# Banded attention heads: plain transposes, row factors spread by a product of ones, interleaved score halves, and a new deal of gate products

### What does this kernel compute?

```python
def sliding_window_attention(q, k, v, sinks):
    ...
    s = jnp.einsum('bnqhgd,bnkhd->bnhgqk', qb, kc).astype(jnp.float32) * (HEAD_DIM ** -0.5)
    ...
    s = jnp.where(mask[None, :, None, None], s, -jnp.inf)
    ...
    p = jax.nn.softmax(jnp.concatenate([s, sink_b], axis=-1), axis=-1)[..., :-1]
    o = jnp.einsum('bnhgqk,bnkhd->bnqhgd', p.astype(v.dtype), vc)
    return o.reshape(B, S, SWA_Q_W)

def diff_attention(q, k, v, lam):
    ...
    def block(i):
        ...
        p = jax.nn.softmax(jnp.where(causal, s, -jnp.inf), axis=-1)
        a = p[:, :, 0] - lam * p[:, :, 1]
        return jnp.einsum('bhqk,bkhe->bqhe', a.astype(v.dtype), v)
...
mixed = jax.nn.sigmoid(ga) * ya + jax.nn.sigmoid(gb) * yb
x = x + mixed @ w_o[l]
```

### What does the change do?

A banded unit is now turned by plain transposes, unnormalised, and its halves are turned in two calls with the iteration's gate matmuls between them. The product of a matrix of ones with the diagonal matrices spreads the reciprocals of the row sums over bank 4, just ahead of the unit's product with V. ScalarE copies that bank to SBUF (`take_rows`, after the exponentials of the running unit). VectorE multiplies the unit's output by it while taking it out of PSUM (`divide`), where ScalarE copied it before. The next unit's turn waits for `take_rows`. The scores of a differential unit wait for both halves of the previous exponentials and alternate between the halves for each 512 keys. In the iteration after the next to a banded unit the gate matmuls come ahead of the turn, and they are dealt anew, 64 in all as before.

```diff
--- before.py
+++ after.py
@@ -37,7 +37,7 @@
 UNITS = [(kind, i, j) for i in range(NT) for kind, j in [("swa", 0)] + [("diff", j) for j in range(4)]]
 NU = len(UNITS)
 AHEAD = 4
-FILLS = [2] * 15 + [2, 2, 2, 1, 1] * 2 + [2, 2, 1, 1, 1] + [2, 1, 1, 1, 1] + [1, 1, 1, 1, 1]
+FILLS = [4, 4, 3, 3, 2] + [3, 3, 2, 2, 2] + [2] * 5 + [2, 2, 2, 1, 1] + [1, 1, 2, 1, 1] + [1] * 5 + [1, 1, 1, 1, 0] + [1, 1, 1, 0, 0]
 
 
 def shape_constants():
@@ -173,7 +173,8 @@
         ring = [reg_ka[:, 0:1024], reg_ka[:, 1024:2048], reg_g[:, 0:1024], reg_g[:, 1024:2048]]
         pT_s = [early[:, c * 1024:(c + 1) * 1024] for c in range(2)]
         diag = [early[:, 2048 + c * 512:2048 + (c + 1) * 512].rearrange("p (j q) -> p j q", j=4) for c in range(2)]
-        junk_q = early[:, 3072:3072 + P]
+        junk_q, ones = early[:, 3072:3072 + P], early[:, 3200:3200 + HD]
+        rows = early[:, 3328:3840]
         sg = [[early[:, (2 * b + c) * 512:(2 * b + c + 1) * 512] for c in range(2)] for b in range(2)]
 
 
@@ -188,6 +189,7 @@
         rope_ready, rope_turned, qk_stored = sem("rope_ready"), sem("rope_turned"), sem("qk_stored")
         lam_dot, lam_exp = sem("lam_dot"), sem("lam_exp")
         score_ready, max_ready, exp_ready = sem("score_ready"), sem("max_ready"), sem("exp_ready")
+        ones_ready, rows_done, rows_taken, swa_taken = sem("ones_ready"), sem("rows_done"), sem("rows_taken"), sem("swa_taken")
         sinks_ready, r_ready, diag_ready = sem("sinks_ready"), sem("r_ready"), sem("diag_ready")
         mix_ready, low_turned, high_turned = sem("mix_ready"), sem("low_turned"), sem("high_turned")
         pT_act, pT_dve = sem("pT_act"), sem("pT_dve")
@@ -281,14 +283,15 @@
                 sp.dma_start(x2[:, t, :], x_d[t]).then_inc(x_back[t], 16)
         @block.gpsimd
         def _(pool):
+            pool.wait_ge(proj_taken, NPROJ)
+            pool.memset(ones, 1.0).then_inc(ones_ready, 1)
             for u in range(NU):
                 kind, i, j = UNITS[u]
                 if kind == "swa":
                     pool.wait_ge(r_ready, i + 1)
                     if i:
 
-                        pool.wait_ge(low_turned, low_turns(u))
-                        pool.wait_ge(high_turned, high_turns(u))
+                        pool.wait_ge(pv_ready, UNITS.index(("swa", i - 1, 0)) + 1)
                     for c in range(2):
                         pool.tensor_tensor(diag[c], ident.unsqueeze(1).to_broadcast([P, 4, P]),
                                            r8[:, 4 * c:4 * c + 4].unsqueeze(2).to_broadcast([P, 4, P]), ALU.mult).then_inc(diag_ready, 1)
@@ -368,14 +371,18 @@
 
             def finish(u):
                 kind, i, j = UNITS[u]
+                if kind == "swa":
+                    return
                 act.wait_ge(pv_ready, u + 1)
-                if kind == "swa":
-                    act.activation(qaT[:, :, i * P:(i + 1) * P], bank[6][:, :].rearrange("p (j q) -> p j q", j=4),
-                                   ACT.Copy).then_inc(o_taken, 1)
-                    return
                 r = rinv[:, 2 * (u % 4):2 * (u % 4) + 1]
                 act.activation(junk_q, bank[6][:, 0:P], ACT.Square, scale=r, accum_out=ssb[:, 4 * i + j:4 * i + j + 1])
                 act.activation(obn[:, i, j, :], bank[6][:, 0:P], ACT.Copy, scale=r).then_inc(o_taken, 1)
+            def take_rows(i):
+                act.wait_ge(rows_done, i + 1)
+                if i:
+                    act.wait_ge(swa_taken, i)
+                act.activation(rows, bank[4], ACT.Copy).then_inc(rows_taken, 1)
+
             def take_fill(g):
                 d, half = divmod(g, 2)
                 act.wait_ge(fill_done, g + 1)
@@ -387,6 +394,8 @@
                     take_fill(filled[u - 1])
                 if u < NU:
                     exps(u)
+                if u >= 2 and UNITS[u - 2][0] == "swa":
+                    take_rows(UNITS[u - 2][1])
                 if 1 <= u <= NU:
                     store_p(u - 1)
                 if u >= 2:
@@ -554,11 +563,19 @@
                     if u >= 2:
                         dve.wait_ge(pv_ready, u - 1)
                     dve.tensor_copy(pT[u % 2][:, 512:n], bank[5][:, 0:n - 512]).then_inc(pT_dve, 1)
+            def divide(u):
+                kind, i, j = UNITS[u]
+                dve.wait_ge(pv_ready, u + 1)
+                dve.wait_ge(rows_taken, i + 1)
+                dve.tensor_tensor(qaT[:, :, i * P:(i + 1) * P], bank[6][:, :].rearrange("p (j q) -> p j q", j=4),
+                                  rows.rearrange("p (j q) -> p j q", j=4), ALU.mult).then_inc(swa_taken, 1)
             for u in range(NU + 1):
                 if 1 <= u <= NU:
                     mix(u - 1)
                 if u < NU:
                     maxima(u)
+                if u >= 2 and UNITS[u - 2][0] == "swa":
+                    divide(u - 2)
                 if 1 <= u <= NU:
                     store_p(u - 1)
             dve.wait_ge(subln_rms, 1)
@@ -648,33 +665,30 @@
                     if u >= 1:
 
                         pe.wait_ge(exp_ready, exps_before(u - 1) + c + 1)
-                    for h in range(0, n, 512):
-                        w = min(512, n - h)
+                for h in range(0, n, 512):
+                    w = min(512, n - h)
+                    for c in range(2):
                         ins = pe.matmul(pair[c][:, h:h + w], qbT[64 * c:64 * c + 64, j, i * P:(i + 1) * P],
                                         kbT[64 * c:64 * c + 64, j, k0 + h:k0 + h + w], start=True, stop=True)
-                    ins.then_inc(score_ready, 1)
-
-            def turn_p(u):
+                        if h + w == n:
+                            ins.then_inc(score_ready, 1)
+
+            def turn_p(u, c=0):
                 kind, i, j = UNITS[u]
                 n = len(keys_of(UNITS[u]))
-                if u >= 1:
-                    pe.wait_ge(pT_act, low_turns(u))
-                    if high_turns(u):
-                        pe.wait_ge(pT_dve, high_turns(u))
+                if u + c:
+                    pe.wait_ge(pT_act, low_turns(u) + c)
+                    if high_turns(u) + (c if i else 0):
+                        pe.wait_ge(pT_dve, high_turns(u) + (c if i else 0))
+                if u and UNITS[u - 1][0] == "swa":
+                    pe.wait_ge(rows_taken, units_before("swa", u))
                 if kind == "swa":
-                    for c in range(2):
-                        pe.wait_ge(diag_ready, 2 * i + c + 1)
-                        if c:
-
-                            pe.wait_ge(pT_act, low_turns(u) + 1)
-                            if i:
-                                pe.wait_ge(pT_dve, high_turns(u) + 1)
-                        for m in range(n):
-                            for h in range(4):
-                                ins = pe.matmul(bank[4 + m][:, h * P:(h + 1) * P],
-                                                probs[u % 2][c][:, (h * n + m) * P:(h * n + m + 1) * P], diag[c][:, h, :],
-                                                start=True, stop=True)
-                            ins.then_inc(low_turned if m == 0 else high_turned, 1)
+                    pe.wait_ge(exp_ready, exps_before(u) + c + 1)
+                    for m in range(n):
+                        for h in range(4):
+                            ins = pe.transpose(bank[4 + m][:, h * P:(h + 1) * P],
+                                               probs[u % 2][c][:, (h * n + m) * P:(h * n + m + 1) * P], ident)
+                        ins.then_inc(low_turned if m == 0 else high_turned, 1)
                     return
                 pe.wait_ge(mix_ready, u + 1 - units_before("swa", u + 1))
                 for m in range(n):
@@ -691,9 +705,17 @@
                 pe.wait_ge(pT_act, low_turns(u + 1))
                 if high_turns(u + 1):
                     pe.wait_ge(pT_dve, high_turns(u + 1))
+                if u >= 2:
+                    pe.wait_ge(o_taken, u - units_before("swa", u))
                 if u >= 1:
-                    pe.wait_ge(o_taken, u)
+                    pe.wait_ge(swa_taken, units_before("swa", u))
                 if kind == "swa":
+                    if i == 0:
+                        pe.wait_ge(ones_ready, 1)
+                    pe.wait_ge(diag_ready, 2 * i + 2)
+                    for c in range(2):
+                        ins = pe.matmul(bank[4][64 * c:64 * c + 64, :], ones, diag[c].rearrange("p j q -> p (j q)"), start=True, stop=True)
+                    ins.then_inc(rows_done, 1)
                     for m, kt in enumerate(keys):
                         for c in range(2):
                             ins = pe.matmul(bank[6][64 * c:64 * c + 64, :], va[:, kt, c * HD:(c + 1) * HD],
@@ -744,16 +766,22 @@
             pe.wait_ge(qk_stored, TURNED_CHUNKS * NT)
             pe.wait_ge(proj_taken, NPROJ)
             for u in range(NU + 2):
+                kinds = [UNITS[u - back][0] if 0 <= u - back < NU else None for back in range(3)]
                 if u < NU:
```

(9 more changed lines are left out.)

### What does the profiler show before the change?

The page is one execution under the profiler, slowest core; times in us unless marked ns, Lnnn a source line. Parts: engine busy times, 40 slices in busy tenths (PEclk is TensorE's granted clock), DMA queues, the critical chain, the costliest instruction groups (busy, mean ns, idle before and its releaser), DMA issues.

```text
span 2925.7 us, 62643 instructions
## 1 busy us (share of the span) xinstructions
PE 2590.7 (89%) x22912; PEld 1152.9 (39%) x22913; DVE 1433.5 (49%) x2629; ACT 370.7 (13%) x910; POOL 738.0 (25%) x639
## 2 busy tenths in 40 slices
PE   8999999999989589799999899899899879997665
PEld 4644556544435233244443334343234323432111
DVE  4331456311033446466666566566466546654334
ACT  2001455300002100000000000000000000000002
POOL 0000000000001324244444333344234324432112
PEclk9999899999999689899999999999899989998877
DMA  3110000401054696811555556842986774489984
GB/s 136 58 43 0 8 8 1 152 21 29 1 181 128 179 342 212 317 25 25 194 195 195 195 193 224 332 137 82 342 301 211 256 267 154 162 298 366 384 330 137
DMA packets 166115, 499.13 MB, mean 171 GB/s; under 512 B 46272, under 2 KB 82496, under 8 KB 133056
## 3 DMA queue, kind: packets, MB, share of 16 engines
q1 hardware_dynamic: 108288, 459.90, 41.7%
q0 software_dynamic: 29168, 38.39, 6.8%
q10 hardware_dynamic: 28608, 0.19, 0.5%
HBM read 466.57 MB, written 32.15 MB: 170 GB/s over the span
## 4 chain that ended last, share of the span: by engine, by line
PE 43%; DMA 25%; issue 2%; DVE 1%; SPq 1%; ACT 0%; DVEq 0%; ACTq 0%; POOLq 0%; POOL 0%
PE xbank L1396 24%; DMA w_hi<-in_w 17%; PE xbank L1419 13%; DMA reg_r<-in_w 8%; PE xbank L1364 3%; PE xbank L1406 1%; PE xbank L1350 1%; PE xbank L1413 0%; DVE reg_h L1326 0%; DMA w_hi<-in_b 0%; SPq L982 0%; DMA reg_h<-acc_rows 0%; PE xbank L1337 0%; SPq L991 0%; DMA acc_rows<-stage,idxs 0%
## 5 line engine op out<-in xcount | busy, mean ns | idle before, releaser
L1296 DVE COPY reg_r<-reg_r 128x2048 f32 x580 | 678.4, 1225 | 449.9 <-DMA reg_r<-in_w 219.1
L1396 PE MATMUL xbank<-reg_r,stage 128*32 128x512 f32 x4640 | 569.8, 627 | 102.8 <-DVE reg_r L1296 80.6
L1419 PE MATMUL xbank<-reg_r,stage 128*32 128x256 f32 x9280 | 562.8, 392 | 72.7 <-DMA reg_r<-in_w 72.2
L1396 PE MATMUL xbank<-w_hi,stage 128*32 128x512 f32 x4640 | 554.6, 613 | 54.7 <-DMA w_hi<-in_w 54.7
L1419 PEld LDWEIGHTS xbank<-reg_r,stage 128*32 128x32 f32 x9280 | 312.9, 113 | 310.4 <-DMA reg_r<-in_w 96.2
L1047 POOL DMA_INDIRECT acc_rows<-stage,idxs x145 | 331.7, 2288 | 121.3 <-POOL idxs L1044 110.3
L1396 PEld LDWEIGHTS xbank<-reg_r,stage 128*32 128x32 f32 x4640 | 158.5, 114 | 424.8 <-issue 276.3
L1396 PEld LDWEIGHTS xbank<-w_hi,stage 128*32 128x32 f32 x4640 | 154.8, 112 | 390.2 <-issue 264.4
L1044 POOL TENSOR_TENSOR idxs<-idxa,tok 128x1 int32<-128x1 int32 x145 | 28.7, 198 | 961.2 <-ACT stage L1114 924.5
L608 PE MATMUL pair<-reg_r,reg_h 128*128 128x512 f32 (+1 forms) x640 | 253.5, 551 | 0.3 <-DMA reg_r<-in_w_in 0.3
L1037 POOL DMA_INDIRECT stage<-xn_rows,idxg x147 | 196.4, 1336 | 120.9 <-POOL idxg L1034 112.5
(11 more groups left out here) (201 smaller groups left out, 2047.5 us busy)
## 6 DMA issues: line engine op xcount, KB each, us to landing
reg_r<-in_w SPq DMA_DIRECT2D x256, 1024.0 KB
w_hi<-in_w SPq DMA_DIRECT2D x128, 1024.0 KB, 5.2
idxa<-slot_rows ACTq DMA_DIRECT2D x596, 0.2 KB
reg_r<-in_w_in SPq DMA_DIRECT2D x4, 2048.0 KB, 7.7
reg_g<-in_w_in SPq DMA_DIRECT2D x10, 512.0 KB, 3.8
reg_r<-in_x SPq DMA_DIRECT2D x8, 512.0 KB, 3.5
reg_r<-in_w_o SPq DMA_DIRECT2D x1, 4096.0 KB, 26.8
reg_h<-in_x SPq DMA_DIRECT2D x8, 512.0 KB, 7.5
```

What stands on the lines that cost most here:

```text
L1296: dve.tensor_copy(w1k[k], lo_from[:, bass.ds(slot, 1), k, :].rearrange("p o n -> p (o n)")).then_inc(w1_filled[k], 1)
L1396: ins = pe.matmul(up_bank[b][QB * c:QB * c + QB, :].rearrange("p (h k q) -> p h k q", h=2, q=QB), xT[b][:, QB * k:QB * k + QB], w1k[k].rea ...
L1419: ins = pe.matmul(y_bank[b][QB * j:QB * j + QB, 0:DG], actT[b][:, QB * k:QB * k + QB], w2r[:, k, j * DG:(j + 1) * DG], start=False, stop=( ...
```

### What were the times without the change?

| | before |
|---|---|
| median time, us | 2932.94 |
| profiled execution, us | 2927.53 |
| its span, us | 2925.7 |
| TensorE busy in the span, us | 2590.7 (89%) |
| VectorE busy, us | 1433.5 (49%) |
| ScalarE busy, us | 370.7 (13%) |
| GpSimd busy, us | 738.0 (25%) |
| attention units, us from the span's start | about 284 to 541 |

### Faster or slower?

About level: a run takes 0.27% less time than it did.

| | before | after |
|---|---|---|
| median time, us (20 runs each) | 2938.03 | 2928.82 |
| ratio after / before | | 0.9973, 95% interval 0.9962 to 0.9983 |
| span of the profiled execution, us | 2925.7 | 2923.5 |
| first banded scores to the first gate product behind the units ("the stretch"), us | 261.22 | 253.76 |

The kernel became faster by 0.27% by the ratio, some 8 us of 2938 (the medians of all runs differ by 9.2). The stretch became 7.5 us shorter in the two traces, and behind it the gates and branch projections run alike, 259.0 us fully busy in both, so the gain is made in the units. The spans of the two profiled executions differ by 2.2 us only, as what follows the units took 6.3 us longer in the one after; the experts' matmuls waited 131.8 us for their weights there, 126.9 before.

A forecast was written before the change was run, and what follows sets the result against it. The prediction took TensorE to bound the attention, with the loop of maxima and exponentials close behind. Its terms, -21 + 8 + 5 - 4 - 2 = -14 us, gave 2919 us, with a range from 2906 to 2935.

The forecast's parts named there:

- the sign: Whole kernel: faster, by 14 us to 2919 us; chances 0.45 faster by over 0.5%, 0.43 within 0.5%, 0.12 slower.
- TensorE works without a break, so what it saves is gained: Attention: TensorE runs nearly without a break, maxima and exponentials close behind; what the change saves there shifts everything after it.
- The turn saves 2.9 us in each of seven blocks and 1 in the first, 21 in all: Banded units' turns: plain transposes and a covered stall cut 5.1 us to about 2.2; entered as -21 us.
- With gate matmuls between the halves the stall is covered: Between a banded turn's halves: gate matmuls cover TensorE's stall for VectorE's copy of the first half; part of the 2.9 us.
- The spreading costs 8 us of work and 5 us of delay: Product of ones: 1.0 us per block on TensorE; rows' copy and multiplication delay up to 1.3 us per block, half charged.
- The new deal gives 4 us: Gate matmuls: two taken from each of the last four blocks, 7.5 us, into slack of the first two; half counted.
- The alternating halves give 1 or 2 us: Scores of the differential units: alternating between the two halves saves 1 or 2 us, entered as -2.

### Why the sign was right and the size was not

The kernel became faster by 0.27% (some 8 us), because plain transposes halve the instructions of the banded turns, the transpositions of the banded heads' probabilities: 120 for 240, 17.7 us busy for 38.2. With the deal of the gate matmuls and the order of the score halves put back, turns and row spreading alone shorten the attention stretch (the 261.2 us from the first scores of the banded heads to the first gate product behind the attention) by 19.4 us, to 241.8, and the whole time to 0.9919 of before. With the old turns kept, the new deal and the new order alone gave nothing (ratio 1.0000); put on top of the turns they take 11.9 us of the stretch back, so that 7.5 us are left. (Blocks of 128 query rows are counted from 0.) The forecast was 14 us, as the sum -21 + 8 + 5 - 4 - 2.

- **TensorE works without a break, so what it saves is gained.** This held for the turns and the row spreading, and was used beyond the point where it ends. With these two alone TensorE's busy time in the stretch fell by 17.0 us (236.9 to 219.9) and the stretch by 19.4. The deal and the score order then took another 9.7 us off the busy time (to 210.2), and the stretch grew by 11.9; in the last three blocks TensorE stood idle for 7 to 10 us each. The Trainium skill, in Perfetto Trace Analysis, Identifying the Most-Contended Engine, says that the busy share of matmuls is no good measure of how close a kernel is to roofline. No run here measures that distance; of the 26.7 us of busy time that the whole change removed, most became waiting.
- **The turn saves 2.9 us in each of seven blocks and 1 in the first, 21 in all.** The mechanism was right, the sum too small. With turns and rows alone, the two iterations from the banded scores to the second differential scores shortened by 2.5 to 2.9 us in blocks 2, 3, 5 and 6, as said. In blocks 1, 4 and 7 they shortened by 4.4 to 6.4, in block 0 by 6.8: 33.7 us in all. In block 0 each half of the old turn was released by another engine's work (the first by GpSimd's diagonals, 0.90 us of idle time, the second by ScalarE's copy, 0.78), which the forecast had not priced. The rest goes with the clock, which the forecast had taken as full: in the iteration of the turn the kernel before ran at a granted clock of 0.55, 0.64, 0.86 and 0.77 in blocks 0, 1, 4 and 7, the turns and rows alone at 1.00, 0.62, 1.00 and 1.00; in the four other blocks the two differ by at most 0.05. In block 1, low in both, each half of the old turn took 3.75 us (1.95 and 2.02 in block 5 at full clock), so that more was saved there too. What set the clock is not shown, and the forecast's mechanism does not explain this part of the gain. The Trainium skill says in Perfetto Trace Analysis, Transposes, that a logical transpose is to be done by the transpose operation and not by an ordinary matmul; the trace agrees, with 17.7 us busy for 38.2.
- **With gate matmuls between the halves the stall is covered.** This held for the turns and rows alone, where the second half waits 0.0 us, and failed in the whole change, where it waits 3.8 us in the last four blocks (0.93 in block 4). The copy of the first half stands in ScalarE's queue behind both exponentials, and scores that wait for both halves of the previous exponentials make these later: in block 4 the second exponential starts 11.49 us behind the banded scores, and 10.47 with the old score order put back, where the wait is 0.0 too.
- **The spreading costs 8 us of work and 5 us of delay.** Right in size with turns and rows alone: the iteration that holds it grew by 13.4 us over the eight blocks. The split was not right. Leaving the spreading out of the whole change shortened that iteration by 8.8 us. Moving ScalarE's copy ahead of the exponentials shortened it by 4.8, all in the last four blocks, and in the last three it was then as long as without any spreading (6.43 and 6.42 us in block 6). So the delay was some 5 us, as forecast, and TensorE's own work some 4 and not 8: it was paid in the early blocks, at 0.8 us each, and hidden in the late ones. The other 5.6 of the 14.4 us by which the iteration had grown in the whole change are not the spreading. They fit VectorE's mixing, which the long turn had hidden, and the new deal in the first block (0.85 us less there with the old deal put back); the part of the mixing was only argued. The stretch as a whole fell by 7.0 us with the copy moved and by 6.1 with the spreading left out, at unlike clocks.
- **The new deal gives 4 us.** This step failed. It rests on TensorE bounding the late blocks, which the same change ends. With the old deal put back, the last four blocks took the same (146.4 and 146.7 us) and the first two were 2.8 us shorter: there 2.8 of the 7.5 us of added matmuls are paid.
- **The alternating halves give 1 or 2 us.** This step failed. The halves lie on different rows of the array and overlapped before, wherever the second did not have to wait: scores over 640 keys took 1.29 us from their start to the next instruction before (414.30 to 415.59) and 1.28 after (400.20 to 401.48). Over 896 keys both halves took 1.72 us before (478.09 to 479.81), and one half by itself 1.70 (452.51 to 454.21, with turns and rows alone). The Trainium skill, in TensorE: Matmul & The Clock Gate, Part 3: Packing small matmuls, says that matmuls on distinct row groups run concurrently; the trace agrees. What the edit really changed is the wait: the first half now waits for the second half's exponentials, which brought the 3.8 us of stall above.

Deal and score order hurt together more than singly. Undoing the deal alone gave 2.5 us, the order alone 4.2, both 11.9; in time, only undoing both can be told from the whole change (0.9919, interval to 0.9945, against 0.9973, from 0.9962). In block 6 the order alone accounts for the loss of 3.2 us in these traces: the whole change leaves TensorE idle for 2.77 us before the first differential scores, which then run at a granted clock of 0.51 (3.27 us for 1.7), and the turn behind them waits another 1.12; with the old order put back the block takes 33.48 us, with both undone 33.50. What undoing both gives beyond the two single gains, 5.2 us, comes from blocks 0, 5 and 7 (1.5, 2.4 and 3.5 us, less 2.1 in the others). In blocks 5 and 7 the clock differs: 0.90 and 0.92 with the old order alone, 1.00 and 0.93 with the old deal alone, 1.00 in both with both undone. So a lower clock is the likely cause of that part. It was read from one trace of each kernel, and longer gaps of 3.43 and 3.10 us before the same scores in blocks 4 and 5 left the clock at 1.00, so it stays a likely cause and not a shown one. The loss of 3.5 us in the first block needs no clock: 1.00 in both.

### What carries over to other kernels?

When a change shortens the engine that bounds a loop, price the other parts of the same change by the loop that is left, not by the old one: gate matmuls moved out of the late blocks were worth nothing there (146.4 us with the move, 146.7 without), and cost 2.8 us where they were put. Before two matmuls are interleaved to overlap, see in the timeline whether they overlap already, and count the wait that the new order makes common to both. A small copy is best placed by what stands ahead of it in its engine's queue: in the last three blocks it was hidden ahead of the exponentials, and behind them it held up the next turn and VectorE.

### What was not expected of the hardware?

- The granted clock of TensorE fell from 1.00 to 0.51 behind 2.77 us of idle time in block 6 of the changed kernel, and stayed at full behind 3.43 and 3.10 us in its blocks 4 and 5, and behind 2.76 us in another kernel; the scores concerned took 3.27 us from their start to the next instruction, where 1.7 us is enough at full clock.
- The kernel before ran its first two blocks at a granted clock of 0.79 and 0.83; in all the kernels changed here, the one with the old turns among them (1.00 and 0.94), they ran at 0.88 to 1.00. What made the difference stays open.
